# Entry of the first gated feed-forward: two norms from one set of sums, and four up-projection tiles in one loop with x and h

### What is the reference?

```python
def first_block(...):                                  # two layers; layer 0 shown
    h = rms_norm(x, norm_g[0, 0]) * (1.0 + sc_m) + sh_m
    y = conformer_conv(h, ...)                         # ends with u @ w2 + b2
    x = x + g_m * rms_norm(y, norm_g[0, 1])            # first norm of the change
    h = rms_norm(x, norm_g[0, 2]) * (1.0 + sc_f) + sh_f   # second norm of the change
    y = conv_ffn(h, ...)
    x = x + g_f * rms_norm(y, norm_g[0, 3])
    ...
def conv_ffn(h, w_in, dw, dwb, w_out):
    u = causal_dwconv(h @ w_in, dw, dwb)               # width 3
    g, v = split(u, 2, axis=-1)
    return (silu(g) * v) @ w_out
# x: 512 positions x 1024; w_in 1024 x 5632; w_out 2816 x 1024; sc, sh, g from silu(c) @ mod_w + mod_b
```

### What was edited?

The y squares of six tiles, the same weighted by the squared gain, and the products x*y are gathered while the last conformer product runs; from these sums come both the variance of y and that of the new x, on 128x4 columns. One loop then makes x and h tile by tile (`joint_dve`), and `gemm_ahead` runs four accumulators beside it as tiles of h come. Eight banks are in turn for the first two groups. In group j = 0 of feed-forward 0 ScalarE and VectorE use `beside_ahead`; SyncE's program is as before.

```diff
+        def split_ahead(hand, more=0):
+            presplit(hand, hand.block + AHEAD + 1 + more)
+
...
-        ALONE = ("f0", "f1")
+        ALONE = ("f1",)
+
+        GATHERED = {"cy": 6}
+        gain_sq = sb("gain_sq", [P, DT, 2])
+        rx4, kept4, work4 = cols(4), cols(4), cols(4)
+        RX = 5
...
+        def gather_products(s, Y, g, ready):
+            for t in range(GATHERED[s]):
+                dve.wait_ge(*ready(t))
+                if t > 1:
+                    dve.wait_ge(*dve_done["acc1", s, t - 2])
+                dve.e.tensor_tensor(tmp[2 + t % 2][:, :], Y[t], x_tile(t), ALU.mult).then_inc(*dve_done.up(("xy", s, t)))
+                dve.wait_ge(*act_done["sq", s, t])
+                if t == 0:
+                    dve.e.tensor_scalar(tmp[1][:, :], sq[0][:, :], gain_sq[:, 0, 1:2], None, ALU.mult).then_inc(*dve_done.up(("acc2", s, 0)))
+                else:
+                    dve.wait_ge(*dve_done["acc2", s, t - 1])
+                    dve.e.scalar_tensor_tensor(tmp[1][:, :], sq[t % 4][:, :], gain_sq[:, t, 1:2], tmp[1][:, :], ALU.mult,
+                                               ALU.add).then_inc(*dve_done.up(("acc2", s, t)))
+                dve.wait_ge(*dve_done["xy", s, t])
+                if t == 0:
+                    dve.e.tensor_scalar(tmp[0][:, :], tmp[2][:, :], g[:, 0:1], None, ALU.mult).then_inc(*dve_done.up(("acc1", s, 0)))
+                else:
+                    dve.wait_ge(*dve_done["acc1", s, t - 1])
+                    dve.e.scalar_tensor_tensor(tmp[0][:, :], tmp[2 + t % 2][:, :], g[:, t:t + 1], tmp[0][:, :], ALU.mult,
+                                               ALU.add).then_inc(*dve_done.up(("acc1", s, t)))
+                yield
+
...
+        def joint_gathered(s):
+            n = GATHERED[s] - 1
+            open_bank(NRM, [(dve_done, ("varx", s))])
+            two_sums(part, pool_done["gathered", s, n], 0, ones[:, 0:1], 1, True, False)
+            two_sums(tmp[1], dve_done["acc2", s, n], 1, ones[:, 0:1], 1, False, False)
+            two_sums(tmp[0], dve_done["acc1", s, n], 8, ones[:, 0:1], 1, False, False)
+
+        def joint_tile(s, t, g):
+            last = t == DT - 1
+            pe.wait_ge(*dve_done["gain_sq", s])
+            two_sums(sq[t % 4], act_done["sq", s, t], 0, gain_sq[:, t, :], 2, False, last)
+            two_sums(tmp[2 + t % 2], dve_done["xy", s, t], 8, g[:, t:t + 1], 1, False, last).then_inc(
+                *norm_done.up(("part", s, t), *([("sum", s)] if last else [])))
+
+        def joint_pe(s, to, g):
+            joint_tile(s, DT - 1, g)
+            fill(4)
+            spread(s, [(dve_done, ("yr", to, DT - 1))])
+            fill(2)
+            spread(to, [(dve_done, ("hm", to, DT - 1))], RX, rx4, pool_done["pow", to])
+            fill(6)
+
+        def joint_pool(s, to):
+            pool.wait_ge(*pool_done["mhalf"])
+            pool.e.tensor_tensor(rx4, mhalf, mhalf, ALU.mult).then_inc(*pool_done.up())
+            pool.wait_ge(*pool_done.now)
+            pool.e.tensor_tensor(rx4, rx4, mhalf, ALU.pow).then_inc(*pool_done.up())
+            power(s)
+            pool.wait_ge(*pool_done.now)
+            pool.wait_ge(*dve_done["varx", s])
+            pool.e.tensor_tensor(rx4, kept4, mhalf, ALU.pow).then_inc(*pool_done.up(("pow", to)))
+
...
+        def joint_dve(s, to, Y, g, gain_, shift_):
+            begin_norm(s, D, at=slice(0, 8, 2))
+            split_ahead(dve)
+            dve.wait_ge(*pool_done["pow", s])
+            dve.e.tensor_tensor(work4, banks[NRM][:, 1:8:2], rs4, ALU.mult).then_inc(*dve_done.up())
+            dve.wait_ge(*dve_done.now)
+            dve.e.scalar_tensor_tensor(work4, banks[NRM][:, 8:12], 2.0, work4, ALU.mult, ALU.add).then_inc(*dve_done.up())
+            dve.wait_ge(*dve_done.now)
+            dve.e.tensor_tensor(work4, work4, rs4, ALU.mult).then_inc(*dve_done.up())
+            dve.wait_ge(*dve_done.now)
+            dve.e.scalar_tensor_tensor(kept4, work4, 1.0 / D, kept4, ALU.mult, ALU.add).then_inc(*dve_done.up())
+            dve.wait_ge(*dve_done.now)
+            dve.e.tensor_scalar(kept4, kept4, EPS, None, ALU.max).then_inc(*dve_done.up(("varx", s)))
+
+            def low(t):
+                dve.wait_ge(*act_done["hh", to, t])
+                dve.e.scalar_tensor_tensor(Hl[:, t, :], tmp[2 * (t % 2) + 1][:, :], shift_[:, t:t + 1], Hh[:, t, :].bitcast(F32), ALU.add,
+                                           ALU.subtract).then_inc(*dve_done.up(("h", to, t)))
+
+            dve.wait_ge(*norm_done["spread", s])
+            for t in range(DT):
+                if t > 1:
+                    dve.wait_ge(*dve_done["x", to, t - 2])
+                dve.e.scalar_tensor_tensor(tmp[2 * (t % 2)][:, :], Y[t], g[:, t:t + 1], banks[SPREAD][:, :], ALU.mult,
+                                           ALU.mult).then_inc(*dve_done.up(("yr", to, t)))
+                dve.wait_ge(*dve_done["yr", to, t])
+                dve.e.tensor_tensor(x_tile(t), x_tile(t), tmp[2 * (t % 2)][:, :], ALU.add).then_inc(*dve_done.up(("x", to, t)))
+                if t > 1:
+                    dve.wait_ge(*dve_done["h", to, t - 2])
+                dve.wait_ge(*norm_done["spread", to])
+                dve.wait_ge(*dve_done["x", to, t])
+                dve.e.scalar_tensor_tensor(tmp[2 * (t % 2) + 1][:, :], x_tile(t), gain_[:, t:t + 1], banks[RX][:, :], ALU.mult,
+                                           ALU.mult).then_inc(*dve_done.up(("hm", to, t)))
+                if t == 6:
+                    split_ahead(dve, 1)
+                if t:
+                    low(t - 1)
+            low(DT - 1)
+
+        def joint_act(to, shift_, used):
+            split_ahead(act)
+            act.wait_ge(*used)
+            for t in range(DT):
+                if t == 5:
+                    split_ahead(act, 1)
+                act.wait_ge(*dve_done["hm", to, t])
+                act.e.activation(Hh[:, t, :], tmp[2 * (t % 2) + 1][:, :], ACT.Identity, bias=shift_[:, t:t + 1]).then_inc(
+                    *act_done.up(("hh", to, t)))
...
+        def gemm_ahead(stage, name, X, by):
+            blocks = []
+
+            def product(c, q):
+                while len(blocks) <= 2 * c + q // 4:
+                    blocks.append(next_block(pe, name, 4 * (len(blocks) % 2)))
+                j = blocks[2 * c + q // 4]
+                hi, lo = block_parts(j)
+                xh, xl, ready = X(q)
+                pe.wait_ge(*lo_done(j))
+                pe.wait_ge(*ready)
+                for m in range(2):
+                    o = slice(m * P, (m + 1) * P)
+                    tok = mm3(into[2 * c + m][:, :], (hi[:, q % 4, o], lo[:, q % 4, o]), (xh, xl), q == 0, q == DT - 1)
+                    done = [(stage, 2 * c + m)] if q == DT - 1 else []
+                    if q % 4 == 3 and m == 1:
+                        done.append(("block", j))
+                    if done:
+                        tok.then_inc(*gemm_done.up(*done))
+
+            into = [acc_bank((stage, m), by(m)) for m in range(4)]
+            for q in range(DT):
+                product(0, q)
+                if q:
+                    product(1, q - 1)
+            product(1, DT - 1)
+            aside(pe.beside)
+
+        def beside_ahead(hand, name, k0, k1, groups, evac):
+            for _ in range(groups):
+                for i, _ in kparts(k1 - k0):
+                    next_block(hand, name, k0 + i)
+            for m in range(2 * groups):
+                evac(m)
+            aside(hand.beside)
...
-                begin_norm("cy", D)
-                add_to_x_dve("f0", Y, gain[0, 1], [dve_done["gain", 0, 1], norm_done["spread", "cy"]])
+                dve.within[:] = []
+                all_of(products)
+                for t in (6, 7):
+                    times_x("cy", t, Y, act_done["cy", t])
+                dve.wait_ge(*dve_done["gain", 0, 2])
+                joint_dve("cy", "f0", Y, gain[0, 1], gain[0, 2], shift(0, 3))
...
-                sums_alone(s)
-                row_to_cols(s)
-                fill(4)
-                spread(s, [(dve_done, ("hm", s, DT - 1))])
-                fill(9)
+                if l == 0:
+                    rotate_banks([0, 1, 2, 3, 4, NRM, RX, SPREAD])
+                    gemm_ahead(("up", l, 0), f"ffn_in{l}", HX(s), lambda m: [(dve_done, ("tap2", l, 0, m))])
+                else:
+                    sums_alone(s)
+                    row_to_cols(s)
+                    fill(4)
+                    spread(s, [(dve_done, ("hm", s, DT - 1))])
+                    fill(9)
                 for part, (a, b) in enumerate(FFN_CHUNKS):
                     for j in range(a // 2, b // 2):
+                        if l == 0 and j == 0:
+                            continue
+                        if l == 0 and j == 2:
+                            rotate_banks([0, 1, 2, 3, 4])
                         gemm(("up", l, j), f"ffn_in{l}", HX(s), 0, DT, 2, lambda m, j=j: [(dve_done, ("tap2", l, j, m))])
...
```

(88 more changed lines are left out.)

### What did one profiled run look like?

One profiled execution on the slowest core, in us unless ns is written; L12 is line 12 of the kernel. 1 busy time (PEld: TensorE's weight loads), 2 busy tenths in 40 slices (PEclk: granted clock), 3 DMA queues, 4 the chain that ended last, 5 costly groups with the idle time before them and its releaser, 6 DMA issues.

```text
span 2130.6 us, 26501 instructions
## 1 busy us (share of the span) xinstructions
PE 2038.6 (96%) x10764; PEld 1662.9 (78%) x10766; DVE 1290.8 (61%) x2183; ACT 853.0 (40%) x1430; POOL 169.8 (8%) x112
## 2 busy tenths in 40 slices
PE   6999999999999998999999999999889999999998
PEld 5798688888877966777888887787767788888886
DVE  7765388748736466557765566548876565524632
ACT  3455444324423265534432443332276543412421
POOL 0581100000011000010000000200000010000000
PEclk9999999999999999999999999999999999999999
DMA  8672146655432210113333223222214022332331
GB/s 294 224 222 74 49 151 201 212 177 197 138 99 63 77 60 30 40 40 95 108 101 106 98 94 115 77 67 79 61 49 143 27 90 93 95 99 93 96 99 70
DMA packets 72729, 229.22 MB, mean 108 GB/s; under 512 B 7840, under 2 KB 12832, under 8 KB 72608
## 3 DMA queue, kind: packets, MB, share of 16 engines
q1 hardware_dynamic: 64688, 218.61, 31.8%
q10 hardware_dynamic: 7920, 8.92, 1.3%
HBM read 218.32 MB, written 9.18 MB: 107 GB/s over the span
## 4 chain that ended last, share of the span: by engine, by line
PE 78%; DVE 13%; ACT 5%; issue 3%; POOL 1%; DMA 1%; SPq 0%; DVEq 0%; POOLq 0%; ACTq 0%
PE bank L291 22%; PE bank L292 21%; PE bank L293 21%; PE bank L296 12%; DVE wlo L331 2%; ACT whi L318 1%; PE bank L812 1%; DVE sc L2205 1%; DVE steps L2203 1%; DVE bank L1157 1%; DVE Hl L567 1%; DVE raw L629 1%; DVE XT L563 1%; ACT pr L787 1%; DVE tmp L577 1%
## 5 line engine op out<-in xcount | busy, mean ns | idle before, releaser
L291 PE MATMUL bank<-Hh,whi 128*128 128x512 f32 x1632 | 653.6, 401 | 17.5 <-DVE wlo L331 10.0
L293 PE MATMUL bank<-Hh,wlo 128*128 128x512 f32 x1632 | 640.9, 393 | 0.0
L292 PE MATMUL bank<-Hl,whi 128*128 128x512 f32 x1632 | 640.6, 393 | 0.0
L331 DVE TENSOR_TENSOR wlo<-stg,whi 128x1024 fp32r<-128x1024 f32 (+1 forms) x299 | 358.4, 1203 | 410.4 <-ACT whi L318 409.8
L318 ACT ACTIVATE whi<-stg 128x1024 fp32r<-128x1024 f32 (+1 forms) x309 | 312.8, 1025 | 387.8 <-PE bank L293 382.5
L291 PEld LDWEIGHTS bank<-Hh,whi 128*128 128x128 f32 x1632 | 309.1, 189 | 89.4 <-DVE wlo L331 13.3
L293 PEld LDWEIGHTS bank<-Hh,wlo 128*128 128x128 f32 x1632 | 309.2, 189 | 65.3
L292 PEld LDWEIGHTS bank<-Hl,whi 128*128 128x128 f32 x1632 | 309.5, 190 | 61.8 <-issue 1.0
L291 PE MATMUL bank<-HIDh,whi 128*128 128x512 f32 x352 | 141.7, 402 | 0.0
L293 PE MATMUL bank<-HIDh,wlo 128*128 128x512 f32 x352 | 137.9, 392 | 0.0
L292 PE MATMUL bank<-HIDl,whi 128*128 128x512 f32 x352 | 137.9, 392 | 0.0
(11 more groups left out here) (313 smaller groups left out, 2770.0 us busy)
## 6 DMA issues: line engine op xcount, KB each, us to landing
raw<-in_mod_w SPq DMA_DIRECT2D x96, 512.0 KB, 4.7
stg<-in_ffn_in SPq DMA_DIRECT2D x88, 512.0 KB, 4.0
stg<-in_ff SPq DMA_DIRECT2D x64, 512.0 KB, 3.6
stg<-in_ffn_out SPq DMA_DIRECT2D x40, 512.0 KB, 3.8
stg<-in_cm_w SPq DMA_DIRECT2D x24, 512.0 KB, 4.4
stg<-in_gates SPq DMA_DIRECT2D x16, 512.0 KB, 3.5
stg<-in_z_ch SPq DMA_DIRECT2D x12, 512.0 KB, 3.6
bias_kept<-out_b ACTq DMA_DIRECT2D x20, 256.0 KB, 2.1
```

Source lines behind the costliest of these rows:

```text
L291: pe.e.matmul(out_, l[0], r[0], start=start, stop=False, skip_group_check=True)
L292: pe.e.matmul(out_, l[0], r[1], start=False, stop=False, skip_group_check=True)
L293: return pe.e.matmul(out_, l[1], r[0], start=False, stop=stop, skip_group_check=True)
L331: hand.e.tensor_tensor(wlo[j % NW][:, 0:n * c], stg[j % NSTG][:, 0:n * c], whi[j % NW][:, 0:n * c].bitcast(F32), ALU.subtract).then_inc(*m ...
```

### How long did it take before?

| | |
|---|---|
| time, median of 3 runs | 2129.82 us (2126.08 to 2134.34) |
| profiled execution | 2132.47 us, span 2130.6 us |
| PE, DVE, ACT busy | 96%, 61%, 40% of the span |
| high split `whi` (L318, ACT) | 1025 ns, x309 |
| low split `wlo` (L331, DVE) | 1203 ns, x299 |
| modulation product (L629, DVE) | 1218 ns, x72, the last at 577.7 us |
| a block's matmuls (128x512, x24) | 0.227 us apart when dense |
| TensorE's granted clock, whole span | 0.984 |

### Did it help?

Change in run time: +12.8%.

The changed kernel takes 2401.88 us (2399.90 to 2403.76, four runs), the kernel before 2129.36 us in the same comparison: 272.5 us more, a ratio of 1.1278 with a 95% interval of 1.1264 to 1.1292. The prediction was 2416 us, range 2360 to 2475.

What follows compares the result with a forecast made beforehand. The prediction took a VectorE chain to bound the entry, then SyncE's issue order to make blocks serial: 473 + 109 = 582 us from about 288 to 870, before about 577, less 8: +286 us, so 2416 us, range 2360 to 2475.

Steps and rivals of the forecast that it cites:

- a count that no longer matched: First feed-forward group: SyncE takes four steps, VectorE's helper one; fetch, splits and product turn serial from block 6, +286 us.
- The price of a block: Blocks 6 to 57, first feed-forward: issue, landing, two splits, product and gaps take some 9.1 us; TensorE needs 5.45.
- a landing of 5.1 us: First feed-forward, each weight block: the transfer's share of the serial time per block, 5.1 us.
- the serial stretch: First feed-forward: fifty-two blocks and ten groups of evacuations, 473 + 109 = 582 us, from about 288 to 870.
- The 8 us credited: End of the serial blocks: 8 us subtracted from the loss, as TensorE stood that far behind in the kernel before.
- The forecast's terms: First feed-forward: 582 us from about 288 to 870, that point before at about 577, less 8 us: +286 us.
- The gain at the entry: Entry of the first feed-forward: joining the norms and running four tiles' products beside the loop takes out about 12 us.
- the 2.65 forecast: Joint loop at the entry: four VectorE operations of 0.66 us, 2.65 us a tile, for eight tiles.
- the other outcome that the prediction named: Whole kernel: about 2117 us if SyncE's order did not bind and only the entry's 12 us remained; faster by over 0.5%: 0.06.

### Why was the prediction right, and which terms were mis-sized?

**The main cause: a count that no longer matched.** SyncE issues the transfers of weight blocks and of mod_w rows in turn, and each row waits for a modulation product of VectorE. In the first group of the feed-forward SyncE still made four such steps, VectorE's new helper one, a lag of three. From there on the transfer of each block was released by the very product that stands in front of that block's low split, so transfer, two splits and product ran one behind the other for 52 blocks. The prediction named this, and three runs show it: with VectorE back at four steps in that group the changed kernel took 2134.2 us, with SyncE brought down to one step and VectorE untouched 2130.9 us, and the kernel before, with VectorE's products put three steps later in the same way and nothing else changed, 2396.4 us; the changed kernel took 2401.9 us, the kernel before 2129.4 us. The lag alone is 267 of the 272.5 us.

**The step count across the engines was what decided, not the code on the path.** Nothing that the change calls is slow. VectorE is busy 217.6 us in the 560 us of the starved stretch (300 to 860 us) and was busy 216.3 us in the 292 us before. No engine is full there. The Trainium skill, Perfetto Trace Analysis, section Optimization Strategy, says that the same gap repeated on the engine that should be saturated can mean too few buffers for the next tile. The gaps are of that kind here (50 waits of TensorE, 211.2 us in all), but the three buffers were as before and sufficed when SyncE's order was changed alone (2130.9 us): only one of them was in use at a time, since the next transfer was issued only behind the split and the product of the block before.

**The price of a block was 0.7 us too high.** The prediction added issue, landing, two splits and product up to 9.1 us a block, with a landing of 5.1 us as in the busy stretch before. Measured, the product in front of the first such split ended at 291.4 us, and the low split of block 57, the last of the 52, at 838.7; before the change that split ended at 570.1. VectorE's timeline, changed kernel and kernel before (start us, us, engine, line, operation, then idle before it and its releaser):

```profile
837.52 1.23 DVE L331 TENSOR_TENSOR wlo<-stg,whi 128x1024 fp32r<-128x1024 f32 x1 [7.29 <-ACT whi L318]
```

```profile
568.90 1.22 DVE L331 TENSOR_TENSOR wlo<-stg,whi 128x1024 fp32r<-128x1024 f32 x1
```

Less the evacuations of 10 x 4.35 + 9 x 7.2 = 108.3 us the stretch leaves 439 us for 52 blocks, 8.4 us each. The landing had a median of 4.5 us, with the transfers at 100 GB/s in place of 188. That is 34 us less than forecast. Smaller terms went the other way: the serial stretch began at 291.4, not 288 us, and the same split was done at 570.1 us before, not 577. The 8 us credited because TensorE ran that far behind the splits before were there: it came to block 57 at about 578 us before (289.4 us plus 53 blocks of 5.45 us, without a wait), now at 838.8, right behind the split. The forecast's terms (582 us from 288, less 577 and 8) give 285 us, and 285 - 34 + 3 + 7 = 261 us is the way from 578 to 838.8.

Behind that block the prediction put nothing, and about 10 us more came. The last add to y of this feed-forward began at 894.6 us, before at 627.9, so 266.7 us later; one more wait of 3.2 us is part of it. What follows took 1507.3 us, before 1502.7, and 1501.3 to 1505.2 in the other four kernels; why it is longer here is not settled. Together 271.3 us in the profiles, 272.5 in the medians. The mechanism was right; that the time came within 14 us of the forecast is in part chance, as errors of both signs met.

**The gain at the entry was 9.6 us, not 12, and was not kept.** The joint loop takes 2.83 us a tile in place of the 2.65 forecast. The first group is done early, but its four evacuations come together, from 277 to 290 us, so the next low split comes late. With the lag taken out, TensorE waits there once, 5.2 us with SyncE's order mended and 6.7 us with VectorE's, and its granted clock from 293 to 320 us is 0.94 and 0.87, where it is 1.00 before. So the other outcome that the prediction named, faster at about 2117 us if SyncE's order did not bind, fell too: with that order mended the kernel took 2130.9 us, +0.16% with an interval of -0.03% to +0.35%, and with VectorE's mended 2134.2 us, +0.26% (+0.12% to +0.40%). The profiles show where the gain went: from the first matmul of the second group to the last add to y it took 338.5 us before (289.4 to 627.9), with SyncE's order mended 346.8 (277.6 to 624.4) and with VectorE's 349.1 (280.5 to 629.6). So 8.3 and 10.6 of the 9.6 us were gone by the end of this feed-forward, most of it the one wait and the slower matmuls right behind it. What is left is less than single profiles differ by ahead of the entry, where the last evacuation of y began between 236.9 and 241.1 us in the six kernels.

**TensorE's clock fell, and that was a consequence.** TensorE was busy 60.4 us longer in all. The granted clock is 0.82 of full over the starved stretch, a mixture of the levels 2.4 and 1.2 GHz, where it was 1.00 before, and TensorE had waited up to 11.5 us ahead of a block. With the step counts level again the clock of the whole kernel is 0.98 of full, as before the change, in place of 0.94. From 300 to 847 us the chain of waits holds no matmul, so faster matmuls would only have waited longer. The Trainium skill, TensorE: Matmul & The Clock Gate, section HAM oscillation — how this bites in real kernels, describes a loop in which the work of a round is shorter than the wait for its data and each round begins cold, at the low clock. This trace agrees in part: behind a wait of 6.9 us that ended at 829.1 us the matmuls began 0.43 us apart, behind one of 1.6 us that ended at 838.8 us 0.23 us apart, so not every block began cold; and the waits were shorter than the work, 4.2 us in the mean against 5.45 us of matmuls a block at full clock. The slower matmuls cost next to nothing in the starved stretch, since there the wait is what sets the round.

### What carries over to other kernels?

Where engines step through shared work by counting calls, a helper that replaces another on one engine must make as many steps as each other engine makes, at about the same blocks. Here nothing came to a stop when it did not, and the prefetch was gone for nearly the whole stage. On a queue that carries two streams, ask of every wait in one stream what it holds up in the other, and how many blocks lie between the release and the use: here a lag of two steps cost 59 us and a lag of three 272 us. Half the former bandwidth with every engine partly idle was here the sign of an order, not of a rate.

### What did the runs show that was not expected?

- In the starved stretch SyncE issues a mod_w row and a weight block 0.37 us apart (291.46 and 291.83 us), both behind one product. In the same feed-forward of the kernel before, from 284 to 577 us, two issues never stood closer than 1.13 us; earlier in that kernel some did, at 90.67 and 91.04 us.
- The loss over lag is a cliff: with VectorE's steps level with SyncE's the kernel took 2134.2 us, two behind 2188.8 us, three behind 2401.9 us. One behind was not run. Two behind, a pair of blocks shares one fetch chain, and what the matmuls do not cover is the evacuations in that cycle: four blocks took 28.4 us against 21.8 us of matmuls.
- A weight block of 512 KB in the up projection landed in 4.5 us (median) with the row issued 0.37 us ahead of it at a DMA share of 0.29, and in 4.9 us (285 to 577 us) at 0.57 before: the issue order made the single transfer no slower.
